# Compression's first layer over token pairs in 128 rows

## The diff under test

The first layer now works on pairs of neighbouring tokens: even tokens' 64 channels in rows 0 to 63, odd tokens' in rows 64 to 127, so that one matmul contracts over 128 rows. The weights are the stationary operand (128 columns), and 93 columns move: 31 blocks of group 0, 31 of group 1, and 31 of the position vector, whose first column, copied by ScalarE, is added as the bias of the GELU. The result comes out with the hidden channels in rows, so the four transposes and their copies go. Keys and values take one stretch each, 16 matmuls a stretch over two raw tiles, and the raw tiles are four instead of eight. VectorE writes the pairs as it evacuates the two projections (four half-height operations each), in place of one evacuation each and four later additions. Seven dense jobs follow the second layer in place of four; the total number of dense jobs stays.

```diff
--- before.py
+++ after.py
@@ -78,7 +78,7 @@
     for name, n in [("norm0", 8), ("norm1", 8), ("norm2", 8), ("norm3", 8), ("norm4", 8), ("norm5", 8),
                     ("mem_norm", 8), ("gn_nsa", 4), ("gn_conv", 4), ("conv_w", 12), ("b_ada", 48),
                     ("norm1_2", 8), ("conv_w2", 32), ("conv_b2", 8), ("mlstm_g", 4), ("norm2_2", 8),
-                    ("final_g", 8), ("cond", 8), ("pe", 32), ("b_if", 2),
+                    ("final_g", 8), ("cond", 8), ("pe", 16), ("b_if", 2),
                     ("w2k", 256), ("w2v", 64)]:
         SMALL[name] = (at, n)
         at += n
@@ -137,10 +137,9 @@
         for c in (1816, 2328, 1304):
             out.append(tile_k(w_in[:, c + j * P:c + (j + 1) * P]))
             n = 3 * j + (1816, 2328, 1304).index(c) - 2
-            if n in range(4):
-                w = i["cmp_v_w1" if n // 2 else "cmp_k_w1"][0]
-                one = w.reshape(4, 8, HD, P).transpose(0, 2, 1, 3).reshape(4, HD, 1024)
-                out.append(np.concatenate([one, one], axis=1)[n % 2 * 2:n % 2 * 2 + 2])
+            if n in range(2):
+                w = i["cmp_v_w1" if n else "cmp_k_w1"][0]
+                out.append(w.reshape(2, KD, P, P).transpose(0, 2, 1, 3).reshape(2, P, D))
     out.append(token_tiles(np.pad(w_in[:, 896:1304], ((0, 0), (0, 104)))))
     out.append(tile_k(i["w_out"][0]))
     out.append(tile_k(i["mem_wkv"][0][:, :256]))
@@ -182,7 +181,7 @@
 
 
 
-KINDS = ("S" * 11 + "RRSRRSRRSRR" + "S" * 10 + "S" * (8 + 8) + "".join("SS" + "A" * n for n in ADA) + "S" * 24
+KINDS = ("S" * 11 + "RRSRR" + "S" * 12 + "S" * (8 + 8) + "".join("SS" + "A" * n for n in ADA) + "S" * 24
          + "S" * (8 + 1 + 4 + 4 + 4 + 8) + "SSS" * KD + "S" * (8 + 16))
 
 
@@ -219,7 +218,7 @@
           "conv_w": cols(i["conv_w"]), "b_ada": cols(i["b_ada_2"]), "norm1_2": cols(i["norm1_g_2"]),
           "conv_w2": cols(i["conv_w_2"]), "conv_b2": cols(i["conv_b_2"]), "mlstm_g": cols(i["mlstm_norm_g_2"]),
           "norm2_2": cols(i["norm2_g_2"]), "final_g": cols(i["final_g_2"]), "cond": cols(i["c_2"])}
-    a["pe"] = np.concatenate([i["cmp_pe"][0].T] * 2, axis=0)
+    a["pe"] = i["cmp_pe"][0].reshape(2, 8, P).transpose(2, 1, 0).reshape(P, 16)
     a["b_if"] = np.pad(np.stack([i["b_igate_2"][0], i["b_fgate_2"][0]], 1), ((0, P - BH), (0, 0)))
     w2k, none = i["cmp_k_w2"][0], np.zeros((P, HD), np.float32)
     a["w2k"] = np.concatenate([w2k, none, none, w2k], axis=1)
@@ -263,7 +262,7 @@
 
         if (nc.sbuf_base + -nc.sbuf_base % 32) % 64:
             sb("up_to_a_line", [P, 8])
-        sb("two_lines", [P, 32])
+        sb("two_lines", [P, 48])
         arena_base = nc.sbuf_base + -nc.sbuf_base % 32
         assert arena_base % 256 == h_base % 256
         arena = sb("arena", [P, ARENA])
@@ -291,7 +290,7 @@
         bias_sel = at(17424, NH, T)
         bias_win = at(21520, NH, 384)
         bias_cmp = at(24592, NH, NT, 32)
-        hid = at(25616, 2, 2, 32)
+        hid = at(25616, 2, 32)
         gsig = at(25904, NT, 24)
         conv_y = at(26004, 2, T)
         kcmp_diag = at(27028, 2, 32)
@@ -300,8 +299,8 @@
         o_mean = at(27860, 2, NT)
 
 
-        placed = at(0, 4, T)
-        hid_rows = at(2048, 4, P)
+        pairs = at(0, 2, 8, 3, 32)
+        pe_sum = at(1536, 2)
         square_acc = at(2048, T)
         def split(name, base, first, *dims):
 
@@ -463,6 +462,7 @@
         conv_ready = sem("conv_ready")
         cmp_hidden = sem("cmp_hidden")
         cmp_pe_ready = sem("cmp_pe_ready")
+        cmp_pe_sum = sem("cmp_pe_sum")
         cmp_gelu = sem("cmp_gelu")
         cmp_turned = sem("cmp_turned")
         cmp_turned_out = sem("cmp_turned_out")
@@ -959,22 +959,21 @@
             for k in range(8):
                 weight_high(first["qk"] + k)
             j = first["conv"]
-            for k in range(6):
+            for k in range(5):
                 weight_high(j + k)
-            weight_high(j + 6, ahead=0)
-            act_e.wait_ge(cmp_hidden, 2)
+            act_e.wait_ge(cmp_zeroed, 1)
             for kv in range(2):
-                for g in range(2):
-                    a.activation(hid_rows[0:NCMP, 2 * kv + g, :], bank[6 - g][0:NCMP, kv * P:(kv + 1) * P],
-                                 ACT.Gelu_apprx_tanh).then_inc(cmp_gelu, 1)
-            weight_high(j + 6)
-            act_e.wait_ge(cmp_turned, 1)
-            act_e.wait_ge(cmp_zeroed, 1)
-            turned_hid = bank[4][:, 0:P].rearrange("p (a c) -> p a c", a=4)[:, :, 0:NCMP]
-            a.activation(hid[:, 0, :, 0:NCMP], turned_hid[:, 0:2], ACT.Copy)
-            a.activation(hid_four[:, :, :, 0:NCMP], turned_hid[:, 2:4].unsqueeze(2).to_broadcast([P, 2, 4, NCMP]),
-                         ACT.Copy).then_inc(cmp_turned_out, 1)
-            weight_high(j + 7)
+                act_e.wait_ge(cmp_hidden, kv + 1)
+                hidden_ = bank[6 - kv][:, 0:3 * NCMP].rearrange("p (g n) -> p g n", g=3)
+                a.activation(pe_sum[:, kv:kv + 1], hidden_[:, 2, 0:1], ACT.Copy).then_inc(cmp_pe_sum, 1)
+                act_e.wait_ge(cmp_pe_sum, kv + 1)
+                if kv == 0:
+                    a.activation(hid[:, :, 0:NCMP], hidden_[:, 0:2], ACT.Gelu_apprx_tanh,
+                                 bias=pe_sum[:, 0:1]).then_inc(cmp_gelu, 1)
+                else:
+                    a.activation(hid_four[:, :, :, 0:NCMP], hidden_[:, 0:2].unsqueeze(2).to_broadcast([P, 2, 4, NCMP]),
+                                 ACT.Gelu_apprx_tanh, bias=pe_sum[:, 1:2]).then_inc(cmp_gelu, 1)
+            weight_high(j + 5)
             act_e.wait_ge(cmp_kv, 1)
             for g in range(2):
                 rows_ = slice(g * HD, (g + 1) * HD)
@@ -983,7 +982,7 @@
                 rows_ = slice(32 * n, 32 * n + 32)
                 a.activation(vcmp_diag[rows_, :, n, :], bank[2][rows_, 128:256].rearrange("p (g d) -> p g d", g=2),
                              ACT.Copy).then_inc(cmp_done, 1)
-            for k in range(8, 12):
+            for k in range(6, 12):
                 weight_high(j + k)
 
             def square_conv(k):
@@ -1012,7 +1011,7 @@
                 act_e.wait_ge(cmp_shifted, t + 1)
                 a.activation(prob[:, t, 0:256], prob[:, t, 0:256], ACT.Exp, scale=-1.0).then_inc(cmp_prob, 1)
             for t in range(NT):
-                act_e.wait_ge(cmp_turned, 2 + t)
+                act_e.wait_ge(cmp_turned, 1 + t)
                 act_e.wait_ge(pv_done, U_SEL)
                 if t >= 2:
                     act_e.wait_ge(cmp_valued, t - 1)
@@ -1451,6 +1450,21 @@
                     if after:
                         after(pair)
 
+            def pair_tokens(j, kv):
+
+                dve.wait_ge(proj_done, j + 1)
+                for g in range(2):
+                    rows_ = slice(g * HD, (g + 1) * HD)
+                    for odd in range(2):
+                        every = lambda x: x.rearrange("p (n j e) -> p j n e", j=8, e=2)[:, :, :, odd]
+                        last = v.tensor_tensor(pairs[odd * HD:(odd + 1) * HD, kv, :, g, :], every(bank[bank_of[j]][rows_, :]),
+                                               every(rstd[rows_, :]), ALU.mult)
+                last.then_inc(evac_dve, 1)
+
+            for kv in range(2):
+                v.tensor_copy(pairs[:, kv, :, 2, :].rearrange("p j (n e) -> p j n e", e=2),
+                              sm("pe", 0, 16).rearrange("p (j e) -> p j e", e=2).unsqueeze(2).to_broadcast(
+                                  [P, 8, 16, 2])).then_inc(cmp_pe_ready, 1)
             v.memset(kcmp_diag, 0.0)
             v.memset(hid_four, 0.0)
             v.memset(vcmp_diag, 0.0).then_inc(cmp_zeroed, 1)
@@ -1458,15 +1472,11 @@
                 raw_low(0, k, lambda k: sm("norm0", k))
             late_rstd(0)
             for k in range(8):
-                scaled(first["qk"] + k, qk[:, k, :], QS if k < 4 else 1.0)
-
-            dve.wait_ge(*taken(first["qk"] + 7))
-            for kv in range(2):
-                for half in range(2):
-                    one = v.tensor_tensor(placed[:, 2 * kv + half, :].rearrange("p (n j) -> p n j", j=16),
-                                          qk[:, 4 + kv, :].rearrange("p (n j) -> p n j", j=16),
-                                          sm("pe", 16 * half, 16).unsqueeze(1).to_broadcast([P, 32, 16]), ALU.add)
-                    one.then_inc(cmp_pe_ready, 1)
+                if k in (4, 5):
+                    pair_tokens(first["qk"] + k, k - 4)
+                else:
+                    scaled(first["qk"] + k, qk[:, k, :], QS if k < 4 else 1.0)
+
             dve.wait_ge(rcol_done, 1)
             v.tensor_copy(rcol[:, :], bank[7][:, 0:NT]).then_inc(rcol_ready, 1)
 
@@ -2161,37 +2171,28 @@
             last.then_inc(rcol_done, 1)
             dense(3, h_split)
 
-            pe.wait_ge(cmp_pe_ready, 4)
+            pe.wait_ge(cmp_pe_ready, 2)
             for kv in range(2):
-                for j in range(32):
-                    if j % 16 == 0 and (kv or j):
-                        dense(1, h_split)
```

(36 more changed lines are left out.)

## What the kernel has to compute

```python
CMP_STRIDE, CMP_BLOCK, CMP_HIDDEN = 16, 32, 128

def compress_blocks(kv, pe, w1, w2):
    """kv (B,S,G,Dh) -> compressed tokens (B,N_CMP,G,Dh); block i covers [16i, 16i+32)."""
    B, S, G, Dh = kv.shape
    ch = kv.reshape(B, S // CMP_STRIDE, CMP_STRIDE, G, Dh)
    blocks = jnp.concatenate([ch[:, :-1], ch[:, 1:]], axis=2)
    blocks = blocks + pe[None, None, :, None, :]
    n = blocks.shape[1]
    flat = blocks.transpose(0, 1, 3, 2, 4).reshape(B, n, G, CMP_BLOCK * Dh)
    return jax.nn.gelu(flat @ w1) @ w2
...
    kcmp = compress_blocks(k_c, pe, ck1, ck2)
    vcmp = compress_blocks(v_c, pe, cv1, cv2)
```

## Where the time went without the edit

| | us |
|---|---|
| median of 3 runs | 2570.7 |
| lowest and highest | 2569.73, 2570.97 |
| the profiled execution | 2566.09 |
| span of its profile | 2564.3 |
| PE (matmul) busy | 2491.9 (97%) |
| DVE busy | 1666.2 (65%) |
| ACT busy | 971.7 (38%) |
| POOL busy | 1280.1 (50%) |

### Its profile

The page is one execution under the profiler, slowest core; times in us unless marked ns, Lnnn a source line. Parts: engine busy times, 40 slices in busy tenths (PEclk is TensorE's granted clock), DMA queues, the critical chain, the costliest instruction groups (busy, mean ns, idle before and its releaser), DMA issues.

```text
span 2564.3 us, 33209 instructions
## 1 busy us (share of the span) xinstructions
PE 2491.9 (97%) x12623; PEld 2091.8 (82%) x12623; DVE 1666.2 (65%) x2564; ACT 971.7 (38%) x1571; POOL 1280.1 (50%) x667
## 2 busy tenths in 40 slices
PE   9999988999999999999999999999999999999997
PEld 6877765787786777788689999999998888888886
DVE  2346354776502814422369896999864699999995
ACT  3156555222233343632333333434433333333333
POOL 3540331444454333144434787555578676676661
PEclk9999999999999999999999999999999999999999
DMA  5320121655533221022223798898999899999992
GB/s 217 133 74 1 61 71 33 214 192 179 163 102 112 74 91 60 27 96 91 90 83 101 271 302 298 271 310 289 298 350 377 318 370 358 367 369 363 362 357 78
DMA packets 213310, 511.04 MB, mean 199 GB/s; under 512 B 18464, under 2 KB 101408, under 8 KB 212768
## 3 DMA queue, kind: packets, MB, share of 16 engines
q1 hardware_dynamic: 124272, 340.32, 38.1%
q0 software_dynamic: 36864, 134.23, 14.7%
q10 hardware_dynamic: 52016, 34.37, 4.3%
HBM read 456.41 MB, written 52.43 MB: 198 GB/s over the span
## 4 chain that ended last, share of the span: by engine, by line
PE 81%; DVE 6%; POOL 4%; ACT 3%; issue 3%; DMA 3%; SPq 1%; DVEq 0%; ACTq 0%
PE bank L2005 67%; PE bank L2497 3%; POOL weight_split L775 3%; PE bank L2104 3%; PE bank_and L2005 2%; DMA ring<-weights 2%; PE bank_and L1975 1%; PE bank L2094 1%; ACT weight_split L912 1%; POOL weight_split L794 1%; PE bank L1986 1%; PE bank_and L2080 1%; PE bank L2080 1%; DVE h_split L1381 1%; DVE xT L1403 0%
## 5 line engine op out<-in xcount | busy, mean ns | idle before, releaser
L2005 PE MATMUL bank<-h_split,weight_split 128*128 128x384 f32 (+1 forms) x5640 | 1162.9, 363 | 32.1 <-DVE h_split L1381 9.6
L2005 PEld LDWEIGHTS bank<-h_split,weight_split 128*128 128x128 f32 x5640 | 1006.4, 188 | 166.2 <-issue 28.6
L775 POOL TENSOR_TENSOR weight_split<-ring,weight_split 128x1024 fp32r<-128x1024 f32 x185 | 460.2, 2488 | 803.2 <-ACT weight_split L912 803.2
L2005 PE MATMUL bank<-late_weight_split,weighted_split 128*128 128x512 f32 x2268 | 514.6, 389 | 1.2 <-DVE weighted_split L1909 1.2
L2005 PEld LDWEIGHTS bank<-late_weight_split,weighted_split 128*128 128x128 f32 x2268 | 425.7, 188 | 90.2 <-issue 2.0
L805 POOL DMA_INDIRECT arena<-weights,arena x256 | 306.6, 1198 | 211.2 <-DVE arena L1762 123.8
L794 POOL TENSOR_TENSOR weight_split<-ring,weight_split 128x1024 fp32r<-128x1024 f32 x129 | 309.9, 2402 | 68.5 <-ACT weight_split L1246 66.9
L912 ACT ACTIVATE weight_split<-ring 128x1024 fp32r<-128x1024 f32 x185 | 194.9, 1053 | 279.3 <-PE bank L2005 244.7
L1246 ACT ACTIVATE weight_split<-ring 128x1024 fp32r<-128x1024 f32 x130 | 137.6, 1060 | 402.5 <-PE bank L2005 306.7
L1903 DVE TENSOR_TENSOR arena<-arena 128x384 f32<-128x384 f32 x128 | 228.3, 1784 | 4.2 <-DMA arena<-expert_acts 3.8
L794 POOL TENSOR_TENSOR late_weight_split<-ring,late_weight_split 128x1024 fp32r<-128x1024 f32 x63 | 151.9, 2411 | 111.1 <-ACT late_weight_split L1246 110.4
(11 more groups left out here) (351 smaller groups left out, 2804.2 us busy)
## 6 DMA issues: line engine op xcount, KB each, us to landing
ring<-weights SPq DMA_DIRECT2D x497, 512.0 KB
expert_acts<-arena SPq DMA_DIRECT2D x128, 192.0 KB
gates_spread<-arena ACTq DMA_DIRECT2D x24, 1024.0 KB
arena<-gates_spread SPq DMA_DIRECT2D x96, 256.0 KB
arena<-expert_acts SPq DMA_DIRECT2D x128, 192.0 KB
arena<-weights,arena POOLq DMA_INDIRECT x256
arena<-bias_sel ACTq DMA_DIRECT2D x1, 2048.0 KB, 7.6
arena<-bias_band ACTq DMA_DIRECT2D x1, 2048.0 KB, 8.0
```

Source lines behind the costliest of these rows:

```text
L775: nc.gpsimd.tensor_tensor(w_split[:, (count - 1) % 2, 1, :], ring[:, n % RING, :], w_split[:, (count - 1) % 2, 0, :], ALU.subtract).then_i ...
L2005: ins = mm(*args, start=start, stop=stop)
```

## Timing with the edit

The edit hardly moved the run time (-0.2%).

| | before | changed |
|---|---|---|
| median of 20 runs, us | 2569.45 | 2563.6 |
| lowest and highest, us | 2565.41, 2571.12 | 2559.53, 2569.99 |
| ratio, with its 95% interval | | 0.998 (0.9974 to 0.9986) |
| the profiled execution, us | 2566.09 | 2563.74 |

The changed kernel is faster by 0.2%: 5.85 us by the medians, 3.6 to 6.7 us by the interval. The two profiled executions differ by only 2.35 us: that of the kernel before is one of its quicker ones, that of the changed kernel a usual one.

A forecast was written before the change was run, and what follows sets the result against it. The prediction took TensorE to bound the kernel where the change acts: 14.3 us of stretches plus 0.4 us of transposes, less 7.4 us for the new layer, saves 7.3 us, giving 2563.4 us, between 2560.3 and 2567.5.

The forecast's parts named there:

- TensorE bounds the stage, so what leaves its queue leaves the time: Dense jobs around the first compression layer: no idle time before them, so TensorE's saving of 7.3 us shortens the kernel.
- The layer before costs 14.7 us, the new one 7.4 us: First compression layer: four stretches of 3.57 us, 14.3 us, plus 0.4 us of transposes before; two of 3.7 us after.
- A pass of the new layer takes between 0.11 and 0.12 us: New first layer: 64 recorded passes at 0.115 us; rival: unhidden weight loads, about 0.45 us each, kernel 2585 us, slower 0.04.
- The tile behind each raw pair is ready 1.4 us before TensorE comes back: Split tile after each stretch: ready 8.0 us after the dense job ahead began, TensorE back after 9.4 us.
- The rest of the change lies off the path: VectorE and ScalarE work of the change: they also do less, but off the path, so no time was counted.
- The saving reaches the end: Stages after the compression: paced from where it ends, so the 7.3 us saving was expected to reach the kernel's end.

The follow-up runs named there:

- second measurement: The changed kernel measured again beside the kernel with nine idle matmuls, on the same chip: 2561.7 us median of 10, ratio 0.9972 to the kernel before.

## Review

### Why the prediction was right, and where its steps missed

The main cause of the gain, outright: the first compression layer needs half as many stretches of TensorE time, because one pass now covers 128 rows of the contraction for both groups, where a pair of passes covered 64 rows for each, at the same 0.109 us. A stretch lasts 3.49 us after the change and lasted 3.64 us before it, and there are two in place of four; with the four transposes and the breaks that went too, TensorE's queue is 8.6 us shorter from the start of the first layer to that of the second. The kernel went from 2569.45 to 2563.6 us, with 2563.4 us predicted. That the two times differ by only 0.2 us is in part luck: the forecast was a gain of 7.3 us from a kernel before of 2570.7 us (median of 3), and the gain was 5.85 us from one of 2569.45 us (median of 20). The ratio of 0.998 lies on the line between "faster" and "within 0.2%", to which the prediction gave 0.8 and 0.16.

- *TensorE bounds the stage, so what leaves its queue leaves the time.* Right. With 34.4 us of idle matmuls put at the end of the layer the kernel took 28.0 us (23.3 to 32.6) more than the one before, where 28.6 us were due.
- *The layer before costs 14.7 us, the new one 7.4 us.* The new layer's size was right: 2 x 3.49 us and a little for the breaks, 7.2 us. The old one was mis-sized by 1.1 us: it was read from the end of a dense job's row to the start of the next, and that end contains a tail which overlaps the following matmul, while an interrupted dense job takes 5.57 to 5.67 us and not 5.46 us. Start to start it is 15.8 us. The saving there is 8.6 us and not 7.3 us.
- *A pass of the new layer takes between 0.11 and 0.12 us.* Right, at its lower end: 0.109 us. What sets it was left open. It isn't the moving columns: with 31 or 62 of them in place of 93 a stretch stayed at 3.49 us. That it is the loading of the 128 stationary columns is argued, as no run changed their number. Making the weights stationary didn't make a pass shorter, since a pair of passes, one for each group, side by side, had started every 0.109 us before; the halving comes from the number of passes, 64 in place of 128 pairs, and the stationary weights add that the transposes go.
- *The tile behind each raw pair is ready 1.4 us before TensorE comes back.* No wait appeared, as said, but the slack was half of that: TensorE came back after 9.06 us and not 9.4 us, the copy began 4.9 us after the dense job ahead and not 4.5 us, and the subtraction ended at 93.23 us, 0.64 us before the dense job that needs it, at 93.87 us. With one of three passes left out in the ten dense jobs ahead, TensorE waited 0.31 us at this place.
- *The rest of the change lies off the path.* Missed in one term: VectorE's two copies of the position vector stand ahead of its first split. From the landing of the constants to the first dense matmul it took 2.23 us with them, 1.66 us with them moved behind the splits, as in the kernel before: 0.57 us.
- *The saving reaches the end.* Right in its mechanism, incomplete in its size. The change was 8.0 us ahead behind the compression; by the medians it ended 5.85 us ahead, by a second measurement 7.2 us (4.9 to 9.8). No stage takes a fixed share: two kernels whose second layers started 48.8 us apart ended 50.0 us apart. What single traces lose differs with the moment at which a stage is reached. Reached 8 us earlier, the memory attention's output projection ran at a granted clock of 0.54 and 0.57 in two traces of the changed kernel, where it had been 0.76: 1.25 and 1.05 us. Another stretch near 940 us ran at 0.79 and 0.82 where it had been 1.00, 1.7 us; and TensorE's waits for split tiles from 395 to 560 us were 4.5 and 3.4 us in place of 2.0 us (at the same work, with the 34.4 us of idle matmuls, 4.5 us as well). With nine idle matmuls (7.8 us) behind the first layer, which put the later stages back to their old moment, the clocks at these two places were 0.76 and 1.00, the waits 1.8 us, and the kernel took as long as the one before (ratio 0.9994, 0.9985 to 1.0004), so no fixed loss of 2 us belongs to the change. But a third drop, near 1035 us and worth 1.7 us, appeared in one trace of the changed kernel and not in the other, and with the idle matmuls it was there too: such places also differ without a change of moment. In sum, the saving in TensorE's queue was sized 1.3 us too small; the start cost of 0.6 us and the later losses, 2.1 us by the first medians, weren't in it; and the kernel before had been taken 1.25 us too slow.

What stays open: how much of the 8.0 us is lost on average. The first measurement's interval (3.6 to 6.7 us) excludes all of it arriving, the second's (4.9 to 9.8 us) doesn't, and in the second the mean granted clock over all runs was no lower with the change (0.9959) than without it (0.9956). The traces compare one execution of the kernel before, among its quicker ones, with one or two of the changed kernel. Which load or operation makes the split tile near 500 us late was not traced further.

### What to carry to other kernels

When the contraction has only 64 rows, stack two time steps in the 128 rows, even if two groups already run side by side in the row halves, and let the groups move as columns of one matmul. Here a float32 pass with 128 stationary columns cost 0.109 us whether 31, 62 or 93 columns moved, so two groups and a bias vector rode along at no cost. Price a piece of TensorE's queue from start to start of the rows around it, never from an end. A gain of some microseconds early in a long kernel shifts every later stage, and clock drops and near misses of tiles can fall otherwise: of 8.0 us, 5.85 us arrived in one measurement and 7.2 us in another. Putting idle work of the same length in its place shows whether the change has a fixed loss besides; what the shift costs on average takes many executions and not one trace of each kernel.

### What the runs showed of the hardware

In every record of the clock in these traces TensorE was granted one of two levels, 1.2 GHz (0.5) or 2.4 GHz. The changed kernel was at the low one for 20 x 0.17 / 0.5 = 6.8 us near 384 us, by this window:

```profile
372.00:392.00 20.00, 17.30 (x94) 13.21 (x93) 6.63 (x22) 11.08 (x29) 0.00 (x0) 0.83 0.00 1
```

At the same work the kernel before was at it for 7 x 0.24 / 0.5 = 3.4 us, by its window from 392 to 399 us. Yet ahead of the work TensorE had stood still for as long in both, 1.89 us and 1.90 us, waiting for a split. The other traces show either of the two: 6.8 us for the changed kernel again, with the two copies moved, and with one pass of three left out in the dense jobs ahead of the layer; 3.4 us with nine and with 40 idle matmuls and with fewer moving columns. The Trainium skill, "TensorE: Matmul & The Clock Gate", section "What's actually happening", describes the two levels as a gate driven by how busy TensorE has been; the trace agrees in that only these two levels occur and that TensorE had just stood still, or still did, when the clock fell here.

The clock also fell without such a stop. In the kernel with reduced columns TensorE ran a stretch of 32 matmul halves, 28 of them with 31 moving columns, and never stood still around it; right behind it the clock was lowered, and the next dense job took 92.30 - 85.17 = 7.13 us in place of 5.57 us; behind the stretch with 62 columns it did not fall. The windows of the two dense jobs (stretch, its length, busy time and instructions of PE, PEld, DVE, ACT, POOL, PEclk, DMA share, GB/s):

```profile
85.20:92.30 7.10, 7.10 (x26) 5.73 (x26) 0.88 (x2) 1.06 (x1) 0.93 (x1) 0.76 0.59 213
95.80:101.40 5.60, 5.60 (x28) 4.61 (x27) 0.00 (x0) 0.64 (x2) 5.60 (x3) 1.00 0.92 318
```

That is a single execution of that kernel, so it is seen, not established.
